# Splitting the routed rows on VectorE tile by tile, and laying the first expert's gate products between the gathering products

### What is the reference?

```python
def _ec_moe(h, w_router, w_eg, w_eu, w_ed):      # h: 1 x 256 x 1024, modulated rms norm of x
    cap = EC_CAPACITY_FACTOR * T // N_EXPERTS    # 2 * 256 // 16 = 32
    aff = jax.nn.softmax((h @ w_router).astype(jnp.float32), axis=-1)
    gate, idx = lax.top_k(jnp.transpose(aff, (0, 2, 1)), cap)
    xg = h[b_idx, idx]                                                   # 16 x 32 x 1024
    hid = silu(einsum('becd,edf->becf', xg, w_eg)) * einsum('becd,edf->becf', xg, w_eu)   # f = 2048
    yo = einsum('becf,efd->becd', hid, w_ed) * gate[..., None]
    return zeros_like(h).at[b_idx, idx].add(yo)
```

### Which lines change?

- ScalarE rounds the rows to `xn_hi` one tile at a time: the first tile inside `merge_act`, ahead of the norm of the second tile, the second where the whole was rounded before.
- The subtraction to `xn_lo` leaves GpSimd (one instruction for both tiles) and is done by VectorE in two, one behind the first tile's largest logit, one ahead of the second's.
- The first half of the gather uses two PSUM banks (2 and 3) instead of four. Only its first 4 blocks stand ahead of the first expert; blocks 4, 5 stand behind its gate chunk 0, and blocks 6, 7 behind its gate chunk 1.
- The first expert reads its rows straight from `xgT`; its staging copy to `xg` is gone.
- The picks of experts 8 to 15 are made behind the reading of the first half's gather.

```diff
@@ -2256,7 +2256,11 @@
             act.activation(gT[:, 8:16, :], gT[:, 8:16, :], ACT.Sigmoid).then_inc(o_gates_y_rounded, 1)
             for name in MERGE_UNITS:
                 split_upper(act, name)
-            close_act(act, MERGE, rows_ready, [ROWS["out"] + j + 1 for j in range(4)], tmp4)
+            for t in range(TT):
+                post_act(act, MERGE, rows_ready, [ROWS["out"] + j + 1 for j in range(4)], tmp4, t)
+                if t == 1:
+                    round_rows(act, 0)
+                norm_act(act, MERGE, t)
 
         def turned_row(dve, t, j):
 
@@ -2354,10 +2358,14 @@
             act.activation(aff[:, t, :], bank[t][:, 0:NE], ACT.Exp, bias=small[:, 26 + t:27 + t],
                            accum_out=small[:, 28 + t:29 + t]).then_inc(aff_exp, 1)
 
+        def round_rows(act, t):
+            act.wait_ge(norm_done, 4 * NORMED.index(MERGE) + 2 * t + 2)
+            act.copy(xn_hi[:, t, :], xnm[:, t, :]).then_inc(xn_rounded, 1)
+
         def route_act(act):
             route_exp(act, 0)
             turned_row_act(act, 1, 1)
-            act.copy(xn_hi[:, :, :], xnm).then_inc(xn_rounded, 1)
+            round_rows(act, 1)
             route_exp(act, 1)
             grow_out(act.copy, act, 1)
 
@@ -2384,33 +2392,31 @@
             for t in range(TT):
                 last = pe.transpose(bank[3][:, NE * t:NE * t + NE], place[0:NE, 2, t * P:(t + 1) * P], ident[0:NE, 0:NE])
             last.then_inc(aff_code_turned, 1)
-            gather(pe, 0)
+            gather(pe, 0, 0, 4)
 
         HALF = NE // 2
 
-        def gather(pe, half):
-
-            banks = (0, 1, 2, 3) if half == 0 else (2, 3)
+        def gather(pe, half, first, last):
+
             experts = slice(HALF * half, HALF * half + HALF)
-            for k in range(KT):
-                n, b = KT * half + k, bank[banks[k % len(banks)]][:, 0:HALF * CAP]
-                if k >= len(banks):
-                    pe.wait_ge(gather_read, n - len(banks) + 1)
+            for k in range(first, last):
+                n, b = KT * half + k, bank[2 + k % 2][:, 0:HALF * CAP]
+                if n >= 2:
+                    pe.wait_ge(gather_read, n - 1)
 
                 for t in range(TT):
                     if k == 0:
                         pe.wait_ge(place_pick_ready, 2 * half + t + 2)
-                        pe.wait_ge(xn_split, 1)
+                        pe.wait_ge(xn_split, t + 1)
                     pe.matmul(b, xn_hi[:, t, k * P:(k + 1) * P], pick5[:, t, experts], start=t == 0, stop=False)
-                    last = pe.matmul(b, xn_lo[:, t, k * P:(k + 1) * P], pick5[:, t, experts], start=False, stop=t == TT - 1)
-                last.then_inc(gather_ready, 1)
+                    done = pe.matmul(b, xn_lo[:, t, k * P:(k + 1) * P], pick5[:, t, experts], start=False, stop=t == TT - 1)
+                done.then_inc(gather_ready, 1)
 
         def gathered(dve, half):
 
-            banks = (0, 1, 2, 3) if half == 0 else (2, 3)
             for k in range(KT):
                 dve.wait_ge(gather_ready, KT * half + k + 1)
-                dve.tensor_scalar(xgT[:, k, HALF * CAP * half:HALF * CAP * (half + 1)], bank[banks[k % len(banks)]][:, 0:HALF * CAP],
+                dve.tensor_scalar(xgT[:, k, HALF * CAP * half:HALF * CAP * (half + 1)], bank[2 + k % 2][:, 0:HALF * CAP],
                                   mul2[:, k:k + 1], mod[:, 24 + k:25 + k], ALU.mult, ALU.add).then_inc(gather_read, 1)
 
         def turn_gates(pe):
@@ -2428,8 +2434,6 @@
             grow_pool_in(pool, 1, gdiag4)
             pool.wait_ge(rows_ready, ROWS["out"] + 4)
             pool.memset(pg, 0.0).then_inc(pg_zeroed, 1)
-            pool.wait_ge(xn_rounded, 1)
-            pool.tensor_tensor(xn_lo[:, :, :], xnm, xn_hi[:, :, :], ALU.subtract).then_inc(xn_split, 1)
             for i in range(2 * NE):
                 e, t = i // 2, i % 2
                 if i % NE == 0:
@@ -2452,11 +2456,18 @@
                 link(dve.reciprocal(small[:, 30 + t:31 + t], small[:, 28 + t:29 + t]))
                 dve.tensor_scalar(aff[:, t, :], aff[:, t, :], small[:, 30 + t:31 + t], None, ALU.mult).then_inc(aff_done, 1)
 
+            def lower_rows(t):
+                dve.wait_ge(xn_rounded, t + 1)
+                dve.wait_ge(turn_ready, 4 * MERGE + 2 * t + 2)
+                dve.tensor_tensor(xn_lo[:, t, :], xnm[:, t, :], xn_hi[:, t, :], ALU.subtract).then_inc(xn_split, 1)
+
             largest(0)
+            lower_rows(0)
             norm_dve(dve, MERGE, 1)
             turned_row(dve, 1, 0)
             shares(0)
             link(dve.memset(place[0:NE, 1, :], 1.0))
+            lower_rows(1)
             largest(1)
             shares(1)
             dve.wait_ge(aff_code_turned, 1)
@@ -2472,12 +2483,15 @@
             dve.tensor_tensor(place[0:NE, 2, :], place[0:NE, 2, :], place[0:NE, 0, :], ALU.mult).then_inc(place_pick_ready, 1)
             dve.wait_ge(aff_code_turned, 2)
             link(dve.tensor_copy(code, bank[3][:, 0:2 * NE].rearrange("p (t e) -> p t e", t=TT)))
-            for half in range(2):
+
+            def picks(half):
                 experts = slice(HALF * half, HALF * half + HALF)
                 for t in range(TT):
                     dve.tensor_tensor(pick5[:, t, experts], code[:, t, experts].unsqueeze(2).broadcast_to([P, HALF, CAP]),
                                       numbers.unsqueeze(1).broadcast_to([P, HALF, CAP]), ALU.is_equal).then_inc(place_pick_ready, 1)
+            picks(0)
             gathered(dve, 0)
+            picks(1)
 
 
 
@@ -2515,7 +2529,10 @@
             return expert_memory(k).rearrange("p (t n) -> p t n", t=kt)
 
         def expert_pe(pe, e, e2):
-            pe.wait_ge(xg_staged, e + 1)
+            first = type(e) is int and e == 0
+            rows = xgT[:, :, 0:CAP] if first else xg[:, e2]
+            if not first:
+                pe.wait_ge(xg_staged, e + 1)
             for which, ready in ((0, gate_ready), (1, up_ready)):
                 if which == 0:
                     pe.wait_ge(gate_acted, e + 1)
@@ -2524,19 +2541,23 @@
                 for c in range(4):
                     k = 4 * which + c
                     expert_wait(pe, e, k)
+                    if first and which == 0:
+                        pe.wait_ge(gather_read, 2 * c + 2)
                     w = expert_slot(k, 2)
                     for k2 in range(2):
                         for n in range(4):
-                            last = pe.matmul(bank[which][32 * n:32 * n + 32, :], xg[:, e2, 2 * c + k2, :],
+                            last = pe.matmul(bank[which][32 * n:32 * n + 32, :], rows[:, 2 * c + k2, :],
                                              w[:, k2, 512 * n:512 * n + 512], start=c == 0 and k2 == 0,
                                              stop=c == 3 and k2 == 1, tile_position=(0, 32 * n))
                     last.then_inc(expert_used if c < 3 else ready, 1)
-                    if k == PLACES - 1 and type(e) is int and e == 0:
-                        gather(pe, 1)
+                    if first and k < 2:
+                        gather(pe, 0, 4 + 2 * k, 6 + 2 * k)
+                    if first and k == PLACES - 1:
+                        gather(pe, 1, 0, KT)
                         pe.wait_ge(gather_read, 2 * KT)
                         turn_gates(pe)
             pe.wait_ge(hid_done, e + 2)
-            if type(e) is int and e == 0:
+            if first:
                 pe.wait_ge(pgt_done, 8)
             for b in range(4):
                 last = pe.transpose(bank[2][:, b * P:(b + 1) * P], hid[:, e2, b * P:(b + 1) * P], ident)
@@ -2612,9 +2633,11 @@
 
         def expert_dve_first(dve, e):
             dve.wait_ge(scattered, 4 * e + 4)
-            dve.tensor_scalar(xg[:, e], xgT[:, :, e * CAP:(e + 1) * CAP], 1.0, None, ALU.mult).then_inc(xg_staged, 1)
             if e == 0:
+                dve.sem_inc(xg_staged, 1)
                 gathered(dve, 1)
+            else:
+                dve.tensor_scalar(xg[:, e], xgT[:, :, e * CAP:(e + 1) * CAP], 1.0, None, ALU.mult).then_inc(xg_staged, 1)
             dve.wait_ge(pgt_done, 1)
             for half in range(2):
                 p0 = 64 * half
```

### What does the profiler show before the change?

One profiled execution on the slowest core, in us unless ns is written; L12 is line 12 of the kernel. 1 busy time (PEld: TensorE's weight loads), 2 busy tenths in 40 slices (PEclk: granted clock), 3 DMA queues, 4 the chain that ended last, 5 costly groups with the idle time before them and its releaser, 6 DMA issues.

```text
span 2359.4 us, 27328 instructions
## 1 busy us (share of the span) xinstructions
PE 1923.6 (82%) x11120; PEld 1206.8 (51%) x11120; DVE 836.9 (35%) x1514; ACT 702.6 (30%) x1237; POOL 186.9 (8%) x188
## 2 busy tenths in 40 slices
PE   6999999999985665666556665557899999989999
PEld 5766788889841111111111111117749985658985
DVE  5354787856530000000000000006646543546643
ACT  4344576765310000000000000004335532355531
POOL 1200222260020000000000000001000000010000
PEclk9999999999998778878888878788879999999999
DMA  8543243345679999999999999993405544404552
GB/s 348 218 147 133 88 126 125 126 134 208 252 322 427 428 428 428 428 429 429 428 429 428 428 429 429 429 423 114 158 20 186 186 172 181 144 35 165 184 195 108
DMA packets 66003, 619.03 MB, mean 262 GB/s; under 512 B 8032, under 2 KB 16736, under 8 KB 21360
## 3 DMA queue, kind: packets, MB, share of 16 engines
q1 hardware_dynamic: 54304, 598.98, 62.9%
q10 hardware_dynamic: 9248, 10.49, 1.7%
q0 software_dynamic: 2352, 8.19, 1.0%
HBM read 616.52 MB, written 1.11 MB: 262 GB/s over the span
## 4 chain that ended last, share of the span: by engine, by line
PE 53%; DMA 37%; DVE 6%; ACT 3%; issue 1%; SPq 0%; DVEq 0%; ACTq 0%
DMA ring<-in_w_edown 18%; DMA ring<-in_w_eup 17%; PE bank L502 11%; PE bank L504 11%; PE bank L503 11%; PE bank L590 2%; PE bank L2787 2%; PE bank L2530 2%; PE bank L2553 2%; PE bank L561 2%; PE bank L1197 1%; PE bank L1105 1%; PE bank L1768 1%; DMA ring<-in_w_ada 1%; PE bank L575 1%
## 5 line engine op out<-in xcount | busy, mean ns | idle before, releaser
L473 DVE TENSOR_TENSOR ring_parts<-ring,ring_parts 128x2048 fp32r<-128x2048 f32 (+1 forms) x110 | 247.6, 2255 | 170.2 <-ACT ring_parts L467 165.7
L467 ACT CAST ring_parts<-ring 128x2048 fp32r<-128x2048 f32 (+1 forms) x136 | 251.0, 1848 | 174.0 <-DMA ring<-in_w_mlp_out 88.9
L2599 DVE TENSOR_TENSOR work<-bank,work 128x512 f32<-128x512 f32 x14 | 9.7, 692 | 802.5 <-PE bank L2530 802.5
L2530 PE MATMUL bank<-ring,work 128*32 128x512 f32 x1024 | 169.3, 795 | 138.9 <-DMA ring<-in_w_egate 75.0
L2553 PE MATMUL bank<-ring,work 128*32 128x512 f32 x1024 | 172.2, 807 | 106.7 <-DMA ring<-in_w_edown 99.9
L484 POOL TENSOR_TENSOR ring_parts<-ring,ring_parts 128x512 fp32r<-128x512 f32 x92 | 120.8, 1345 | 1233.8 <-ACT ring_parts L467 1233.8
L2530 PE MATMUL bank<-work 128*32 128x512 f32 x1024 | 147.7, 708 | 74.1 <-DMA work<-in_w_eup 63.5
L502 PE MATMUL bank<-hT_hi,ring_parts 128*128 128x256 f32 (+2 forms) x584 | 196.5, 336 | 0.3 <-issue 0.3
L504 PE MATMUL bank<-hT_hi,ring_parts 128*128 128x256 f32 (+2 forms) x584 | 187.2, 321 | 0.0
L502 PE MATMUL bank<-hn_hi,ring_parts 128*128 128x256 f32 x640 | 184.0, 288 | 3.8 <-DVE hn_lo L691 3.8
L503 PE MATMUL bank<-hT_lo,ring_parts 128*128 128x256 f32 (+2 forms) x584 | 187.0, 320 | 0.0
(11 more groups left out here) (387 smaller groups left out, 3134.5 us busy)
## 6 DMA issues: line engine op xcount, KB each, us to landing
ring<-in_w_edown SPq DMA_DIRECT2D x64, 2048.0 KB, 26.2
work<-in_w_egate SPq DMA_DIRECT2D x32, 2048.0 KB, 25.9
ring<-in_w_egate SPq DMA_DIRECT2D x32, 2048.0 KB, 26.0
ring<-in_w_eup SPq DMA_DIRECT2D x32, 2048.0 KB, 26.3
work<-in_w_eup SPq DMA_DIRECT2D x32, 2048.0 KB, 25.9
ring<-in_w_mlp_in SPq DMA_DIRECT2D x32, 1024.0 KB, 4.8
ring<-in_w_mlp_out SPq DMA_DIRECT2D x32, 1024.0 KB, 4.8
ring<-in_w_ada SPq DMA_DIRECT2D x12, 2048.0 KB, 9.3
```

Of the source, the lines that this page charges most:

```text
L467: act.copy(halves_of(name, ring_parts)[1], halves_of(name, ring)[0]).then_inc(hi_made, 1)
L473: dve.tensor_tensor(lo, halves_of(name, ring)[0], hi, ALU.subtract).then_inc(lo_made, 1)
L2530: last = pe.matmul(bank[which][32 * n:32 * n + 32, :], xg[:, e2, 2 * c + k2, :], w[:, k2, 512 * n:512 * n + 512], start=c == 0 and k2 == 0 ...
```

### How long did it take before?

| what | value |
|---|---|
| time, median of 3 runs | 2353.96 us (2350.62 to 2355.24) |
| the profiled execution, its time and its span | 2361.17 us, 2359.4 us |
| busy share PE / DVE / ACT / POOL over the span | 82% / 35% / 30% / 8% |
| chain that ended last | PE 53%, DMA 37%, DVE 6%, ACT 3% |
| DVE subtraction, L473, 128x2048 f32 to fp32r | 2255 ns each |
| granted TensorE clock, each us from 649 to 659 | 0.50; 1.00 from 660 |
| L2382 (clears PSUM banks 4 to 7), 8 matmuls | 655.42 to 660.86 us |
| the pick's last factor ends on DVE (L2472) | 661.38 us |

### What did the forecast say?

The prediction took the end of the first gate product, which releases the waiting weight loads, as the bound; 2.27 + 2.6 = 4.9 us off 2353.96 gave 2349.1 us, range 2346.3 to 2352.2.

### What happened to the run time?

About level: a run takes 0.19% less time than it did.

The changed kernel takes 2348.03 us (median of 8 runs, 2346.38 to 2351.76), the kernel before 2352.89 us (median of 8 runs beside them, 2350.45 to 2356.3). The ratio is 0.9981, with a 95% interval of 0.9972 to 0.9990: a small gain, clear of 1, of 4.9 us in the medians. By the ratio it is 4.5 us, and by the interval 2.4 to 6.6 us, so the gain lies at the 0.2% that the forecast's chances put between "faster" and "within 0.2%".

A forecast was written before the change was run, and what follows sets the result against it.

The forecast's parts named there:

- the forecast's chances: For the whole kernel's time after the change: 0.50 faster, 0.42 within 0.2%, 0.08 slower.
- That the end hangs on this one release: Ahead of the expert stage: every microsecond in when the first gate product ends moves the whole stage and the end.
- The parting of the rows: At VectorE's scaling of the second tile's shares: without GpSimd's subtraction, 0.23 us instead of 2.50, chain 2.27 us shorter.
- The two subtractions on VectorE: Ahead of the norm and the logits: about 1.13 us each, fitting into VectorE's waits of 1.3 and 2.7 us, nothing added.
- The forecast's wait of 2.7 us: VectorE's wait ahead of the logits, claimed to have room for a subtraction of about 1.13 us.
- The gathers: Ahead of the first gate product: four gathers instead of eight and the staging copy, so it starts 2.6 us earlier.
- That the later gathers are hidden behind loads already queued: In the expert stage: second release about 2.9 us behind the first, within a load's 4.9 us, so the stream stays full.
- The strongest way to the other side: Ahead of the expert stage: late clearing products on TensorE, or VectorE held up, leave 3 us of gain, 2351 us.
- the other half of it: On VectorE: the moved subtractions or the two-bank gathers hold it, leaving 3 us of gain, 2351 us.

### Why the prediction came out, step by step

The main cause of the gain of 4.9 us (2352.89 to 2348.03 us) is that the first expert's first gate product ends earlier. Its weights lie in one of six places, and the stream of weights stands still until that product gives the place back (DMA share 0.00 from 657 to 663 us in the changed kernel); from then to the last expert it is full (1.01 at 427 GB/s). In the profiled executions the first waiting load went out 5.59 us earlier, and the last expert's scatter began 6.00 us earlier.

**That the end hangs on this one release: right.** With the changed kernel's products in another order, all sixteen gathers ahead of the gate product, that product came 9.2 us later behind the pick and the kernel took 2356.69 us, 8.7 us more than the changed one. In six kernels (before, changed, each of its two parts alone, before with GpSimd's subtraction started later, and the one with all gathers first) the stretch from the first waiting load to the last expert's scatter was 917.2 to 918.9 us, whatever had happened ahead of it.

**The parting of the rows, forecast 2.27 us: right, and a little low as its size goes.** The parting of the rows into an upper and a lower part left GpSimd for VectorE. The forecast took the price off VectorE's scaling of the second tile's shares, 2.50 us beside GpSimd's subtraction against 0.23 us alone. With this part alone, gathers as before, the kernel took 2350.14 us (ratio 0.9986, 0.9976 to 0.9995), 2.5 us less than the kernel before, and the load went out 2.45 us earlier. In the changed kernel's profiled execution this part gave 3.01 us. The forecast saw that the scaling ended with GpSimd's instruction, but priced it by its length, and that length is a hold until GpSimd has finished: with the gathers' part alone, GpSimd's subtraction in place and the second tile's router logits early, the scaling took 3.62 us and ended at 653.45 us, GpSimd at 653.43. So before the change the chain ended at GpSimd's end, early logits or not (13.64 and 13.66 us behind the first router product); since the change it ends behind the logits. With late logits the scaling ended 2.4 us earlier than before (the parting alone) and 2.6 us earlier (all gathers first, which has the changed kernel's instructions up to the pick), with early ones 3.01 us.

The Trainium skill, page "SBUF — State Buffer", section "Who interferes with whom", says that VectorE and GpSimd share one pair of SBUF ports as an exclusive lock, which whoever issues first holds for the whole instruction, that a `tensor_scalar` can enter a 2-port mode and then contends for it, and that a VectorE instruction with at most one SBUF input outside the 2-port modes does not contend. The traces do not show the mode, but what was held and what was not agrees: the 128x16 `tensor_scalar` was held for 2.50 and 3.62 us, while a largest-eight search (0.42 us), a match and replace (0.40 us) and a copy from PSUM (0.41 us) kept their times beside the same GpSimd instruction when that was started later (these on 16 partitions, the scaling on 128; no run separated the two).

That later start, one wait added to the kernel before and nothing moved, sent the load out 2.50 us earlier and brought the kernel to 2349.55 us (ratio 0.9986, 0.9974 to 0.9998). The gain of this part came from what ran beside the scaling, not from VectorE doing the subtraction sooner.

**The two subtractions on VectorE, counted as costing nothing: right with slow logits, missed by 0.4 us with quick ones.** They took 1.22 and 1.23 us, estimated were 1.13. The first ended 0.2 us ahead of the norm it stands before. The second ended 0.48 us ahead of the logits where these were slow, as in the kernel with the parting alone. In the changed kernel's profiled execution the logits ended near 649.5 us, and the search for the largest began at 649.99, as the subtraction ended, where with the gathers' part alone it began 0.1 us behind logits as quick. So the subtraction cost about 0.4 us there. The forecast's wait of 2.7 us was read from an execution with slow logits (3.09 us, granted clock 0.50 from 649 us on) and shrinks by 1.1 us with quick ones (1.96 us).

**The gathers, forecast 2.6 us: right.** The gate product was expected 2.6 us behind the first gather; it came after 2.62 us, against 5.19 us before. With this part alone, the parting left on GpSimd, the kernel took 2350.14 us (ratio 0.9990, 0.9981 to 1.0000), and the load went out 2.60 us earlier. Dropping the staging copy alone would have been worth about 0.4 us: this is an estimate from the trace of before, where the copy starts at 667.29 us and the product at 667.67; no run had it alone. By it most of the gain comes from four gathers fewer ahead of the product.

**That the later gathers are hidden behind loads already queued: right.** Two of them stand 1.14 us long between the first and the second gate chunk (663.18 to 664.32 us), the second release comes about 3 us behind the first, and the DMA share from 663 us on is 1.01.

**The strongest way to the other side, that the products which clear PSUM banks, at half clock, end later than the shortened chain needs them: did not come.** They ended at 656.44 us in the changed kernel, and the transposes behind them were due at 657.68 us, where TensorE had been idle for 1.24 us. The 0.4 us of the second subtraction is all that came of the other half of it, that VectorE is held up.

The sum was forecast as 4.9 us and 2349.1 us, counted from 2353.96 us for before; measured are 4.9 us between the medians, 2352.89 and 2348.03 us. That the two agree to 0.1 us is luck in part, as the runs leave 2.4 to 6.6 us open. The parts tried alone gave 2.5 and 2.5 us in the medians, each with an interval some 4.5 us wide; that they add up is shown better by the loads, 2.45 and 2.60 us earlier alone and 5.59 us together, where 0.4 to 0.6 us of the last comes from the quick logits of that execution (3.01 us at the scaling, against 2.60 and 2.44 with slow ones).

### What carries over to other kernels?

Where a stage is bound by a stream of loads that recycles a few places, look for the moment at which its first place is given back: what lengthens the chain ahead of that product, on any engine, is paid nearly in full at the end (with all gathers ahead of it this product came 9.2 us later, and the kernel took 8.7 us more). In the changed kernel the DMA engines still carry nothing from 657 us to the load at 663.32 us, some 6 us, which is by estimate what this source can still give. A tiny VectorE instruction that takes ten times its usual time beside a GpSimd instruction, and ends with it, is a hold; before moving the work, try starting GpSimd's instruction after the held one. The two parts of the change add up because both lay on the same chain ahead of the same load. The price of a hold is not the length of the held instruction (2.50 or 3.62 us here for the same end of the chain): it is the distance from GpSimd's end to the moment at which the chain would get there without it.

### What did the runs show of the hardware that was not expected?

- The length of VectorE's scaling of the second tile's shares is a matter of when it was issued: 0.23 us alone, 2.50 and 3.62 us beside the same GpSimd instruction of 4.50 us, ending within 0.03 us of it both times. A `tensor_scalar` of a single element in each partition and a reciprocal, issued just ahead of it with GpSimd already at work, took their usual 0.15 and 0.17 us.
- The granted TensorE clock fell from 1.00 (2.4 GHz) to 0.50 (1.2 GHz) during or behind the second tile's logits, while TensorE was working in short bursts, and not at the same point in all executions: in four of six profiled ones 7.6 to 7.8 us behind the first router product, in two 10.1 to 10.2 us, reckoned from the clock of each microsecond. That is worth 1.1 us in the logits (3.09 against 1.96 us for 16 matmuls). The two late ones are the changed kernel and the one with only the gathers' part of the change. The latter has the same instructions ahead of that point as the kernel before, which stands in the early group, so these instructions don't decide it; what does stays open.
